# Tile-ordered last attention group, moved projection jobs, and reordered expert rounds in a two-block transformer kernel

### What does this kernel compute?

```python
def reference(...):
    x = first_block(x, c, ...)          # SSD + causal "fox" attention, then a routed MoE
    return second_block(x, c_2, ...)    # MLA + three dilated attentions, then an expert-choice FFN

def hierarchical_moe(h, ...):           # 16 experts, each 3 matrices of 1024 x 512 (2 MB)
    ...
    for e in range(N_EXPERTS):
        hid = jax.nn.silu(t @ w_gate[e]) * (t @ w_up[e])
        out = out + gates[:, e:e + 1] * (hid @ w_down[e])

def second_block(x, c, ...):
    mod = (cond @ w_ada[l] + b_ada[l])[:, None, :]
    sh1, sc1, gt1, sh2, sc2, gt2 = jnp.split(mod, 6, axis=-1)
    h = rmsnorm(x, g_norm_mix[l]) * (1.0 + sc1) + sh1
    c_q, c_kv, k_pe, dil, gates = jnp.split(h @ w_in[l], split_at, axis=-1)
    o_a = mla_attention(c_q, c_kv, k_pe, ...)        # normalises c_q and c_kv first
    ...                                              # three groups of dilated attention: outs, lses
    wts = jax.nn.softmax(jnp.stack(lses), axis=0)
    o_b = jnp.einsum('gbsh,gbshc->bshc', wts, jnp.stack(outs)).reshape(B, S, D)
    g_a, g_b = jnp.split(jax.nn.sigmoid(gates), 2, axis=-1)
    x = x + gt1 * ((g_a * o_a + g_b * o_b) @ w_out[l])
    h2 = rmsnorm(x, g_norm_ffn[l]) * (1.0 + sc2) + sh2
    x = x + gt2 * expert_choice_ffn(h2, ...)         # 16 experts, each 3 matrices of 1024 x 2048 (8 MB)
    return rmsnorm(x, g_final)
```

### Which lines change?

Five things change. (1) Units 10 and 11 leave the fox attention: unit 10 stands before `h3T`, unit 11 after the latent projection; half of the first dilated query projection stands behind unit 11 and behind the MLA values, with `spread(8)`. MLA so has six fills instead of eight. (2) A round of the first expert stage starts with its gate and up products; the turned gate rows come behind them, and the sums of a round are taken in the next round, with both pairs of experts added in one PSUM bank. The last round takes its own, the first pair's between the two parts of its last product. (3) The last dilated group goes by tile instead of by head, its gate projections by tile too; the first tile's merge runs on VectorE within the attention. (4) `spread(9)` and `spread(10)` move between the two tiles of `w_out`. (5) In the second expert stage too the turned gate rows come behind the up products.

```diff
-        fox_fills = [ga_fills[0], ga_fills[1], ("unit", 10), ga_fills[2], ga_fills[3], ("unit", 11)]
+        fox_fills = ga_fills
...
+        def moe_order(it):
+            return ["gate0", "up0", *(MOE_SUMS if it else ()), "gw0", "gw1", "gate1", "T0", "up1", *(MOE_NEXT if it < MOE_ROUNDS - 1 else ()), "T1",
+                    "down00", "down01", "down10", "down11", *(MOE_ENDS if it == MOE_ROUNDS - 1 else ())]
+        def sums_in(R):
+            return (moe_rounds[R.it + 1], "sum") if R.it < MOE_ROUNDS - 1 else (R, "end")
...
+        plan_unit(10)
...
+        plan_unit(11)
+        jobs("dil_q0_0_0", 1)
...
+        jobs("dil_q0_0_1", 1)
+        q0_reader.append(job("dil_q0", 1))
+        plan_spread(8)
...
-                return chunk_fills("gates2", w_in2, GATE0, 4)
-            return chunk_fills(f"dil_q{g}", w_in2, dil_col(g, 0), 2) + chunk_fills(f"dil_k{g}", w_in2, dil_col(g, 1), 2)
+                return [("chunk", "gates2", i, t, w_in2, GATE0) for t in range(TT) for i in range(4)]
+            return chunk_fills(f"dil_q{g}", w_in2, dil_col(g, 0), 2)[0 if g else 2:] + chunk_fills(f"dil_k{g}", w_in2, dil_col(g, 1), 2)
...
-        plan_spread(8, 9, 10)
-        plan_by_tile("mixT", "w_out", A["w_out_2"][0])
+        plan_by_tile("mixT", "w_out", A["w_out_2"][0], (9, 10))
...
-        EC_ORDER = ["gw", *(f"gate{b}" for b in range(FB)), *(f"up{b}" for b in range(FB)), *EC_NEXT, *(f"T{b}" for b in range(FB)), "down0", "down1",
+        EC_ORDER = [*(f"gate{b}" for b in range(FB)), *(f"up{b}" for b in range(FB)), "gw", *EC_NEXT, *(f"T{b}" for b in range(FB)), "down0", "down1",
...
+        def dil_unit(g, i):
+            return divmod(i, TT) if g < LAST else divmod(i, DIL_HEADS)[::-1]
...
-            def by_tile(transposed, name, src, ready):
+            def by_tile(transposed, name, src, ready, between=()):
                 for t in range(TT):
+                    if t:
+                        spread(*between)
                     transpose_tokens(transposed, src, ready, (t,))
...
+            def add_pair(R, o, n, t, p, both):
+                return pe.matmul(o, gate_T[:, p, wide(t * P, P)], y_e[p][:, wide(n * BANK, BANK)], start=(p == 0 or not both), stop=(p == 1 or not both))
+            def sums(R):
+                S_, name = sums_in(R)
                 for p in range(2):
-                    out2 = [round_begin(R, f"down{p}{n}") for n in range(2)]
-                    pe.wait_ge(*R.emptied(f"T{p}"))
-                    l = 8 + 2 * p
-                    parts = R.parts(l)
-                    per = 4 // parts
-                    for part in range(parts):
-                        for i in range(2):
-                            pe.wait_ge(*R.arrived(l + i, part))
-                        for c in range(per * part, per * part + per):
-                            for n in range(2):
-                                for i in range(2):
-                                    mm = pe.matmul(out2[n][wide(i * CAP, CAP), :], hidT[:, 4 * p + c, wide(i * CAP, CAP)],
-                                                   R.slot(l + i, (FF // P, D))[:, c, wide(n * BANK, BANK)], start=(c == 0), stop=(c == 3))
-                                if c == 3:
-                                    mm.then_inc(R.pe_done, 1)
+                    for n in range(2):
+                        pe.wait_ge(*R.emptied(f"down{p}{n}"))
+                for n in range(2):
+                    for t in range(TT):
+                        o = round_begin(S_, f"{name}{n}{t}")
+                        for p in range(2):
+                            mm = add_pair(R, o, n, t, p, True)
+                        mm.then_inc(pe_done, 1)
...
+            def first_round(R):
+                before = moe_rounds[R.it - 1]
+                pe.wait_ge(*(before.emptied(MOE_NEXT[-1]) if R.it else emptied(job("moe_first", KC - 1))))
+                products(R, "gate", 0)
+                products(R, "up", 0)
+                if R.it:
+                    sums(before)
+                turned_gates(R, signal("moe_gathered"))
+                products(R, "gate", 1)
+                hidden_T(R, 0)
+                products(R, "up", 1)
+                if R is not moe_last:
+                    gather_next(R, signal("moe_picked"))
+                hidden_T(R, 1)
+                in_one(down_parts(R, 0))
+                if R is not moe_last:
+                    in_one(down_parts(R, 1))
+                else:
+                    last_down = down_parts(R, 1)
+                    next(last_down)
+                    outs = {}
+                    for n in range(2):
+                        pe.wait_ge(*R.emptied(f"down0{n}"))
+                        for t in range(TT):
+                            outs[n, t] = round_begin(R, f"end{n}{t}")
+                            add_pair(R, outs[n, t], n, t, 0, True)
+                    in_one(last_down)
+                    for n in range(2):
+                        pe.wait_ge(*R.emptied(f"down1{n}"))
+                        for t in range(TT):
+                            add_pair(R, outs[n, t], n, t, 1, True).then_inc(pe_done, 1)
...
+            in_one(modulation(10))
...
+            in_one(modulation(11))
+            in_one(channel_job("dil_q0", 0, 0, hT))
...
+            in_one(channel_job("dil_q0", 0, 1, hT))
+            spread(8)
...
-            spread(8, 9, 10)
-            by_tile("mixT", "w_out", h, "mix_ready")
+            by_tile("mixT", "w_out", h, "mix_ready", (9, 10))
...
-                pe.wait_ge(signal("ec_gathered"), R.it + 1)
-                o = begin(R.at("gw"))
-                for t in range(TT):
-                    mm = pe.transpose(o[:, wide(t * P, P)], pick_gate[:, t, 0:P], ident)
-                end(mm)
...
+                pe.wait_ge(signal("ec_gathered"), R.it + 1)
+                o = begin(R.at("gw"))
+                for t in range(TT):
+                    mm = pe.transpose(o[:, wide(t * P, P)], pick_gate[:, t, 0:P], ident)
+                end(mm)
...
-                for n in range(2):
...
+                    def gate_taken(i, t):
+                        take(job("gates2", 2 * i + t), (sig_a, sig_b)[i // 2][:, t, wide(i % 2 * BANK, BANK)])
+                        if i == 3 and t == 0:
+                            dil_exp(2)
+                            gate_sigmoids(0)
+                            logs_and_exps()
+                    return [lambda i=i, t=t: gate_taken(i, t) for t in range(TT) for i in range(4)]
...
-            dil_exp(2)
-            for t in range(TT):
-                step(a.activation, sig_a[:, t, :], sig_a[:, t, :], ACT.Sigmoid, signals=(signal("gate_a_ready"), t + 1))
-                step(a.activation, sig_b[:, t, :], sig_b[:, t, :], ACT.Sigmoid, signals=(signal("gate_b_ready"), t + 1))
-            logs_and_exps()
-            for unit in (8, 9, 10):
-                for n in range(2):
-                    take(job(f"mod{unit}", n), mod[:, (2, 0, 1)[unit - 8], wide(n * BANK, BANK)], ACT.Identity, bias=1.0 if unit == 10 else 0.0)
...
+                if j == 2:
+                    dil_exp(3)
+                    gate_sigmoids(1)
+                    logs_and_exps()
+                    for unit in (9, 10):
+                        for n in range(2):
+                            take(job(f"mod{unit}", n), mod[:, (0, 1)[unit - 9], wide(n * BANK, BANK)], ACT.Identity, bias=1.0 if unit == 10 else 0.0)
...
+            def add_sums(R):
+                S_, name = sums_in(R)
+                for n in range(2):
+                    for t in range(TT):
+                        j, cols = f"{name}{n}{t}", wide(n * BANK, BANK)
+                        dve.wait_ge(*S_.done(j))
+                        step(v.tensor_tensor, y_sum[:, t, cols], S_.bank(j), y_sum[:, t, cols], ALU.add, signals=S_.emptied(j))
...
+            add_row(10)
...
+            add_row(11)
...
+            def last_shift(t):
+                first, last = of_tile(dil_top, t), row_max[:, last_stat(t)]
+                step(v.tensor_copy, of_tile(dil_w[:, 2, :], t), first)
+                step(v.tensor_tensor, first, first, last, ALU.min)
+                step(v.tensor_tensor, of_tile(dil_w[:, 0, :], t), first, of_tile(dil_w[:, 2, :], t), ALU.subtract)
+                step(v.tensor_tensor, of_tile(dil_w[:, 1, :], t), first, last, ALU.subtract, signals=(signal("dil_shift_ready"), 2 + t))
+            def last_weights(t):
+                total = of_tile(dil_sum, t)
+                dve.wait_ge(signal("dil_exp_ready"), 2 + t)
+                step(v.tensor_tensor, total, total, of_tile(dil_w[:, 0, :], t), ALU.mult)
+                step(v.tensor_tensor, of_tile(dil_w[:, 1, :], t), of_tile(dil_w[:, 1, :], t), row_sum[:, last_stat(t)], ALU.mult)
+                step(v.tensor_tensor, total, total, of_tile(dil_w[:, 1, :], t), ALU.add)
+                step(v.reciprocal, total, total)
+                for i in range(2):
```

(115 more changed lines are left out.)

155 lines of the change are left out of this document (84 added, 71 removed).

### What did one profiled run look like?

How to read it: one execution, slowest core, us unless ns; L and a number is a source line. 1 busy time by engine, 2 the same in 40 slices (tenths; PEclk the granted TensorE clock), 3 DMA queues, 4 the chain that set the end, 5 groups by cost and what they waited for, 6 DMA issues and landing times.

```text
span 2166.3 us, 19661 instructions
## 1 busy us (share of the span) xinstructions
PE 1621.6 (75%) x8021; PEld 832.9 (38%) x8021; DVE 431.5 (20%) x918; ACT 280.2 (13%) x629; POOL 64.9 (3%) x87
## 2 busy tenths in 40 slices
PE   7999999889998799999997744654463554555544
PEld 3774654444442577686643311311131111211111
DVE  5521632432223222121325300000000000000001
ACT  6211222020001222121223100000000000000000
POOL 2000000000000100111111000000000000000000
PEclk9999999979999799999999777777787777777677
DMA  9899254739997342444544499999999999999996
GB/s 353 331 366 345 96 176 156 304 138 409 428 427 284 131 156 87 161 141 136 174 138 190 159 428 428 427 429 426 429 426 429 427 428 427 428 427 428 428 428 270
DMA packets 104555, 671.56 MB, mean 310 GB/s; under 512 B 8291, under 2 KB 11048, under 8 KB 71440
## 3 DMA queue, kind: packets, MB, share of 16 engines
q1 hardware_dynamic: 100000, 657.63, 74.7%
q0 software_dynamic: 4032, 12.16, 1.8%
q10 hardware_dynamic: 432, 0.49, 0.1%
HBM read 662.91 MB, written 7.34 MB: 309 GB/s over the span
## 4 chain that ended last, share of the span: by engine, by line
PE 62%; DMA 31%; DVE 3%; ACT 1%; SPq 1%; issue 1%; DVEq 0%; ACTq 0%
PE psum L1057 13%; PE psum L1046 12%; DMA ring<-in_w_up 11%; DMA ring<-in_w_down 11%; PE psum L1593 10%; DMA ring<-in_w_gate 9%; PE psum L1393 5%; PE psum L1429 3%; PE psum L1012 2%; PE psum L1360 2%; PE psum L1134 1%; PE psum L1316 1%; PE psum L1439 1%; SPq L755 1%; PE psum L1459 1%
## 5 line engine op out<-in xcount | busy, mean ns | idle before, releaser
L1593 PE MATMUL psum<-work,prob 128*32 128x512 f32 x1024 | 292.7, 736 | 162.9 <-DMA ring<-in_w_up 87.5
L1593 PE MATMUL psum<-ring,prob 128*32 128x512 f32 x1024 | 292.7, 736 | 138.3 <-DMA work<-in_w_up 83.4
L1057 PE MATMUL psum<-ring,hT 128*128 128x512 f32 x672 | 302.7, 597 | 4.7 <-ACT hT L180 2.9
L1046 PE MATMUL psum<-hT,ring 128*128 128x256 f32 x1152 | 273.2, 382 | 0.0
L1046 PEld LDWEIGHTS psum<-hT,ring 128*128 128x128 f32 x1152 | 210.6, 191 | 33.8 <-issue 8.9
L1593 PE MATMUL psum<-work,hT 128*32 128x512 f32 x512 | 140.8, 712 | 82.5 <-DMA ring<-in_w_down 82.5
L1593 PE MATMUL psum<-ring,hT 128*32 128x512 f32 x512 | 140.8, 712 | 55.6 <-DMA work<-in_w_down 52.3
L1057 PEld LDWEIGHTS psum<-ring,hT 128*128 128x128 f32 x672 | 123.3, 192 | 138.0 <-issue 132.2
L1593 PEld LDWEIGHTS psum<-work,prob 128*32 128x32 f32 x1024 | 70.9, 132 | 268.8 <-issue 268.8
L1593 PEld LDWEIGHTS psum<-ring,prob 128*32 128x32 f32 x1024 | 71.1, 132 | 242.7 <-issue 242.7
L180 ACT ACTIVATE work<-psum 128x512 f32<-128x512 f32 (+2 forms) x99 | 56.9, 575 | 585.8 <-PE psum L1577 236.0
(11 more groups left out here) (332 smaller groups left out, 1476.7 us busy)
## 6 DMA issues: line engine op xcount, KB each, us to landing
work<-in_w_up SPq DMA_DIRECT2D x40, 2048.0 KB, 20.1
ring<-in_w_up SPq DMA_DIRECT2D x40, 2048.0 KB, 20.4
ring<-in_w_gate SPq DMA_DIRECT2D x38, 2048.0 KB, 19.3
work<-in_w_gate SPq DMA_DIRECT2D x38, 2048.0 KB, 19.7
work<-in_w_down SPq DMA_DIRECT2D x38, 2048.0 KB, 19.7
ring<-in_w_in SPq DMA_DIRECT2D x72, 1024.0 KB, 7.4
ring<-in_w_down SPq DMA_DIRECT2D x34, 2048.0 KB, 20.4
ring<-in_w_mod SPq DMA_DIRECT2D x24, 1024.0 KB, 12.7
```

The costliest lines, as they stand in the source:

```text
L1046: mm = pe.matmul(o[:, wide(j * S, S)], w[:, ch], actT[:, c, :], start=(c == 0), stop=(c == KC - 1))
L1057: mm = pe.matmul(o, lhs, w, start=(c == 0), stop=(c == KC - 1))
L1593: mm = pe.matmul(o[wide(i * CAP2, CAP2), :], lhs(chunks_per * piece + c, i), R.slot(l + i, (chunks_per, width))[:, c, wide(b * BANK, BANK) ...
```

### How long did it take before?

| what | value |
|---|---|
| median of 3 runs | 2167.4 us (2165.88 to 2167.68) |
| the profiled execution, its span | 2168.13 us, 2166.3 us |
| TensorE busy (matmul) | 1621.6 us, 75% of the span |
| chain that ended last | PE 62%, DMA 31%, DVE 3% |
| fox attention with four projections and units 10 and 11 | about 284 to 345 us |
| first expert stage: first product, last product with the gates | 468.62 us, ends 694.57 us |
| second expert stage: first product | 1234.22 us |
| last gather product ahead of it ends | 1232.10 us |

### What happened to the run time?

The edit saved 1.1% of the run time.

The changed kernel takes 2143.48 us (2142.71 to 2145.05, 4 runs), the kernel before 2167.36 us beside it: a ratio of 0.9892, 95% interval 0.9875 to 0.9909, or 23.9 us less. The profiled execution took 2143.09 us, with a span of 2141.3 us; 25.0 us less than the span of before.

What follows compares the result with a forecast made beforehand. The DMA queue was taken to limit both expert stages, TensorE to set the pace ahead of the second. Gains of 11, 7 plus 1 to 2, 5, about 2 and 1.5 were stated as 27 us together: 2140 us, range 2130 to 2154.

Steps and rivals of the forecast that it cites:

- The second expert stage only starts earlier: Second expert stage: limited by the DMA queue, it cannot be shortened; each microsecond gained ahead of its first product moves the end by one.
- The last group, about 11 us: End of the last dilated group: going by tile shortens the 18.4 us wait ahead of w_out; about 11 us gained.
- The 1 to 2 us for sigmoids and table loads within the attention: Last dilated group: sigmoids and table loads within the attention cost some 1 to 2 us of the gain.
- The two spreads, put at 4.8 us: Between the two tiles of w_out: the two spreads now stand in the open and cost 4.8 us.
- the 1.6 us of slow clock: First tile's product with w_out: runs 1.6 us shorter without the slow clock that follows an idle wait.
- The latents and MLA, 7 us and 1 to 2 for the clock: Latents to MLA: MLA loses 14 us of fills, pays some 6 back; 7 us gained, 1 to 2 for the clock.
- the whole 10.3 us in the first place: Latent projection to query product: 10.3 us lie between, filled by unit 11 (3.57) and half a projection (6.9).
- a wait for the rotated queries: Ahead of the rotated queries: the other half of the projection partly fills a wait there; no separate size given.
- The clock part of the term: Latents and MLA: 1 to 2 us gained for the clock, besides the 7 us.
- Fox attention, 5 us: Fox attention: loses two units of 3.57 us, unit 10 going into the norm wait ahead of the latent projection; 5 us gained.
- The expert rounds, 2 us and 1.5: Both expert stages: reordered first rounds save the starting wait for gate rows, about 2 us; the second stage starts 1.5 earlier.
- the queue limits the rest of the stage: First expert stage: reordering saves only the wait at the start, about 2 us, since the DMA queue limits the rest.

### Why was the prediction right, and which of its steps were not?

The prediction, 2140 us with 2130 to 2154, held: 2143.48 us were measured. That it came out this close is in part luck: the latents with MLA gave about 9 us less than forecast and fox attention 6.5 more, and the two errors nearly cancel. Its terms also add up to 27.5 to 28.5 us, a little more than the 27 that it states (23.9 were measured).

The main cause: about 21 us of TensorE's time ahead of the second expert stage, work in the open in one place and a wait in another, are gone, in shares of nearly equal size. With the two modulation units put back among the fills of fox attention the kernel took 2153.12 us, 11.0 more than the 2142.14 of the same kernel with them in the norm waits; with the last attention group by head again it took 2153.55, 10.1 more than the changed kernel. The reordered expert rounds alone brought 2.9 us (2164.97 beside 2167.84); the moved halves of the query projection brought nothing that the medians show (2143.48 with them moved, 2142.14 without).

**The second expert stage only starts earlier: right.** The DMA queue moves 427 to 428 GB/s in it before and after; its first product came 24.1 us earlier, and the end 25.0; where the other 0.9 came from is open.

**The last group, about 11 us: right, and for the reason given.** By tile, the first tile was to be merged by the end of the attention, with the two spreads moved between the tiles. The gap from the last projection to the product with w_out went from 18.4 to 4.2 us, and the second tile's wait with the spreads in it gave 3.8 back: 10.3 us. Three small terms were off. The 1 to 2 us for sigmoids and table loads within the attention did not show: the last projection came 12.37 us earlier, and the value projection ahead of the last group 12.37 too (1062.41 to 1050.04). The two spreads, put at 4.8 us, took 3.45. And the product with w_out was to lose the 1.6 us of slow clock, but took 15.67 us (15.56 before).

**The latents and MLA, 7 us and 1 to 2 for the clock: wrong, half a microsecond lost.** The prediction put unit 11 and a half projection between the latents and the query product, and the other half ahead of the rotated queries. The step that failed read the whole 10.3 us in the first place as a hole, and saw a wait for the rotated queries that "the other half partly fills". Only 6.08 us were idle, and the unit took 3.57 of them; the half projection overran the rest and pushed the query product by 4.1 us. The clock part of the term came true in the profiled execution, where the query product took 10.60 us instead of 12.17; but in the kernel that differs only in having the last group by head again, it took 12.29. Ahead of the rotated queries TensorE did not wait at all; the 1.28 us behind them stayed 1.28. So 14 us of projection left MLA, and 11.0 of them (4.1 and 6.9) were put in the open elsewhere, while MLA, from its first scores to the next stage, got only 10.7 us shorter (87.0 to 76.3): units without a fill show small holes, and the first fill waits for a load whose ring slot the moved chunk held. The stretch also took in `spread(8)`, 1.7 us, which the term did not count; without it the moves won about 1 us there, less than the 1.6 of the clock. With the halves put back the kernel took 2142.14 us, ratio to before 0.9892, the same as with them moved.

**Fox attention, 5 us: the mechanism was right, the size was off; 11.5 us by the trace, 11.0 by the run.** The term priced a unit at the 3.57 us that it takes in one go, and counted 5 us for the two. Cut into six pieces between the attention's steps a unit takes 5.9 us, since each piece takes 0.98 us with four or with six matmul records; run in one go within the attention it took 3.6 us and the stage got 2.9 us shorter, of which 1.6 showed in the time. The cost lies in the way the pieces are cut. The Trainium skill, in "TensorEngine Tiling (Array Packing)", under Key Properties, says that different tiles work in parallel and that a change of tiling mode, not only of tile, drains TensorE. The trace agrees with the first: in one go four records with 128x32 weights, one for each group of 32 columns, start within 0.02 us, the next four 0.43 us later, so that the 32 records take 0.112 us each. A piece of two or three products leaves groups empty and still takes two such steps, 0.245 us a record with four records and 0.165 with six. What a piece takes beyond its two steps is about 0.1 us; no run shows whether that is the drain.

The pieces also hid a little of their time. TensorE's waits for ScalarE's probabilities ahead of this stage's projections, in the kernel before (first row) and the changed one (total us, times, longest):

```profile
PE psum L1057 <- ACT probT L180: 1.0, 1, 1.0
...
PE psum L1093 <- ACT probT L181: 2.8, 3, 1.0
```

Without the units 1.8 us more of these holes stay open. And the norm wait took unit 10 for nothing: it ran 6.24 us there (686.76 to 693.00), and TensorE, which stood idle for 13.95 us in this wait before, is idle for 5.07 ahead of the unit and 2.57 behind it.

**The expert rounds, 2 us and 1.5: right at both starts.** The first products came 1.6 and 1.35 us earlier relative to their gathers. In the first stage 1.1 us were given back by its end; the rounds keep their period of 58.28 us (gather to gather, 497.08 to 555.36 before, 483.88 to 542.16 after). The reason given, that the queue limits the rest of the stage, is not borne out by the waits. TensorE is busy for all 58.28 us of such a period, before and after, and none of its waits in the stage is for a load. These are its waits with their total us, times and longest, before (first row, 469 to 694 us) and after (the next two, 455 to 681 us); the last row is where the DMA queue's issues waited most before, and it is for TensorE:

```profile
PE psum L1403 <- DVE cond L180: 0.9, 1, 0.9
...
PE psum L1440 <- DVE more_gated L181: 0.9, 1, 0.9
PE psum L1430 <- DVE hT L181: 0.5, 1, 0.5
...
SPq L723 <- PE psum L1393: 98.0, 12, 13.7
```

The places are freed by TensorE, and the reordering left it as much work as before. The DMA engines are full too (shares of 1.00 and 1.01, at 427 and 421 GB/s), so that with less work for TensorE the queue could be the next limit; no run took work out of the stage.

### What carries over to other kernels?

A gap in a chain is not a hole: read how long the engine is idle, and by which releaser it ends, before you move work into it; what overruns the idle time is paid (4.1 us here for a half projection of 7.1 in 2.5 us of idle time), and work that only stands ahead of a dependent job hides nothing. A job whose products run side by side in several column groups is cut, if at all, where all groups have been filled: cut after two or three of four, each piece took as long as a full set. By the 0.98 us of a piece, four pieces of four products would take about 3.9 us instead of 5.9; that is an estimate, and no run tried it. So the price of a fill is taken from the place and the form in which it runs. Where the DMA queue bounds the last stage from its first load on, the place to save is any open wait ahead of it, and there a merge that can be split by tile is worth the wait that it cuts less what had been hidden in it (14.2 us of wait here, of which 3.8 came back with the spreads).

### What was not expected of the hardware?

A piece of four matmul records and one of six, between matmuls of another shape, both took 0.98 us; 32 of them in a row took 3.57 us. Two, three or four records on different groups of 32 columns start together and take one step of 0.43 to 0.45 us.

The same 4.2 us gap ahead of w_out was followed by a granted clock of 0.66, a mean of the two levels, in the window from 1145 to 1150 us and a product of 15.67 us in the changed kernel, and by 1.00 and 13.97 us with the projection halves put back. The query product behind the latents shows the same: 10.60 us in the changed kernel and 12.29 with the last group by head, behind the same order of work and an idle time of 2.35 and 2.34 us. So a clock term of 1.7 us for a short gap is not to be counted on, either way.

In the merge before the change, two of VectorE's operations on 128x1024 took 3.27 and 3.26 us while GpSimd worked on tiles of the same size (2.91 us each), and other such operations around them 1.23 to 1.24 us; about 4 us of the long wait lie in this. Rows of the chain and of GpSimd's timeline:

```profile
1160.30 3.27 DVE work L180
...
1159.97 5.78 POOL L917 TENSOR_TENSOR h_tok<-h_tok,work 128x1024 f32<-128x1024 f32 x2 [36.08 <-ACT work L180]
```

The Trainium skill, in "SBUF — State Buffer", under "SBUF: two separate sides", says that GpSimd and a VectorE operation with two SBUF inputs exclude each other for a whole instruction. The durations agree with that; no run here took GpSimd's part away.
